# Hybrid HGRN2 and gated delta rule layer on one core: the place of two delta-rule operations in VectorE's program and of the convolution's Silu in ScalarE's

**Profiler page.** How to read it: one execution, slowest core, us unless ns; L and a number is a source line. 1 busy time by engine, 2 the same in 40 slices (tenths; PEclk the granted TensorE clock), 3 DMA queues, 4 the chain that set the end, 5 groups by cost and what they waited for, 6 DMA issues and landing times. The chain is left out here.

```text
span 689.8 us, 13133 instructions
## 1 busy us (share of the span) xinstructions
PE 671.6 (97%) x4585; PEld 641.3 (93%) x4585; DVE 406.0 (59%) x983; ACT 324.2 (47%) x918; POOL 364.8 (53%) x575
## 2 busy tenths in 40 slices
PE   6999999999999999999999999999999999999995
PEld 4799999999999999989999999899999998888884
DVE  7736446278782372687833635878426157856266
ACT  6644441646654416456545254556452354242333
POOL 4446433358782343477824243778442558866324
PEclk9899999999999999999999999999999999999998
DMA  8735233321214347432648332013253324212014
GB/s 276 71 41 88 19 47 75 36 32 32 38 33 63 56 74 37 22 27 34 40 57 72 69 44 31 6 36 51 55 93 137 90 77 176 85 55 85 1 61 183
DMA packets 64005, 44.96 MB, mean 65 GB/s; under 512 B 17447, under 2 KB 59045, under 8 KB 63941
## 3 DMA queue, kind: packets, MB, share of 16 engines
q1 hardware_dynamic: 63764, 43.81, 36.0%
q10 hardware_dynamic: 176, 0.33, 0.1%
HBM read 35.88 MB, written 7.65 MB: 63 GB/s over the span
## 5 line engine op out<-in xcount | busy, mean ns | idle before, releaser
L283 PE MATMUL proj<-uTh,w_high 128*128 128x352 f32 (+4 forms) x768 | 262.3, 341 | 0.0
L283 PE MATMUL proj<-uTh,w_low 128*128 128x352 f32 (+4 forms) x768 | 245.9, 320 | 0.0
L283 PE MATMUL proj<-uTl,w_high 128*128 128x352 f32 (+4 forms) x768 | 245.5, 320 | 0.0
L283 PEld LDWEIGHTS proj<-uTh,w_high 128*128 128x128 f32 x768 | 145.2, 189 | 0.2
L283 PEld LDWEIGHTS proj<-uTl,w_high 128*128 128x128 f32 x768 | 145.2, 189 | 0.0
L283 PEld LDWEIGHTS proj<-uTh,w_low 128*128 128x128 f32 x768 | 144.4, 188 | 0.0
L326 POOL TENSOR_TENSOR w_low<-w_raw,w_high 128x256 fp32r<-128x256 f32 (+1 forms) x48 | 70.2, 1472 | 46.6 <-DVE decay L379 27.3
L1355 POOL TENSOR_TENSOR level_k<-hg_k,f_suffix 128x64 f32<-128x64 f32 (+1 forms) x144 | 62.1, 451 | 12.2 <-PE mix L1846 6.2
L1684 DVE SCALAR_TENSOR_TENSOR conv_out<-conv_in,hg_taps,conv_out 128x352 f32<-128x352 f32 (+2 forms) x81 | 57.9, 715 | 0.0
L1365 POOL TENSOR_TENSOR f_suffix<-f_suffix,f_prefix 128x192 f32<-128x192 f32 (+2 forms) x84 | 47.9, 570 | 18.8 <-DVE f_prefix L1629 4.8
L194 POOL TENSOR_SCALAR gd_ss<-gd_ss 128x3 f32<-128x3 f32 (+1 forms) x28 | 7.2, 258 | 69.1 <-ACT gd_sq L2088 38.5
(11 more groups left out here) (333 smaller groups left out, 1417.0 us busy)
## 6 DMA issues: line engine op xcount, KB each, us to landing
w_raw<-in_w_in SPq DMA_DIRECT2D x32, 512.0 KB, 8.5
x_tile<-in_x SPq DMA_DIRECT2D x8, 512.0 KB, 8.8
w_raw<-y_scratch SPq DMA_DIRECT2D x8, 384.0 KB, 4.1
decay<-gamma_scratch SPq DMA_DIRECT2D x4, 576.0 KB, 3.8
landing<-in_w_out SPq DMA_DIRECT2D x4, 512.0 KB, 7.7
landing<-in_x SPq DMA_DIRECT2D x3, 512.0 KB, 7.5
out_y<-landing SPq DMA_DIRECT2D x3, 512.0 KB, 2.6
y_scratch<-gd_y SPq DMA_DIRECT2D x6, 192.0 KB, 1.9
```

The lines of the kernel that those rows point to most:

```text
L283: last = pe.matmul(acc[:, 0:tw], w[j % 2][:, k, :], u[:, k, t0:t0 + tw], start=(k == 0 and i == 0), stop=(k == KT - 1 and i == 2))
```

**Timings so far.**

| | before |
|---|---|
| median of 3 runs | 690.31 us (689.39 to 690.49) |
| profiled execution: time, span | 691.43 us, 689.8 us |
| PE busy | 671.6 us, 97% of the span |
| VectorE (DVE) busy | 406.0 us, 59% |
| ScalarE (ACT) busy | 324.2 us, 47% |
| GpSimd (POOL) busy | 364.8 us, 53% |
| TensorE clock granted, mean | 0.992 of full speed |

**Computes.**

```python
u = rmsnorm(h, norm_w)
proj = u @ w_in                            # 4 heads of 128 for each of the two mixers
q, k, logf, v = ...                        # HGRN2: silu, sigmoid gates with a lower bound
y_hg = gated_rmsnorm(hgrn2(q, k, v, logf), hg_z)
qkv  = silu(causal_conv(gd_qkv, conv_w))   # 4 taps for each channel
# gated delta rule, chunk by chunk: solve, u = U - W S, o = q S + (q k) u,
# S = exp(g_last) S + k^T u
y_gd = gated_rmsnorm(gated_delta(qkv, g, beta), gd_z)
out  = rmsnorm(h + concat(y_hg, y_gd) @ w_out)
```

**Change tried.** Two places move, and no operation is added or removed. In group 0, at levels 5 and 6, VectorE does the delta rule's operation of that step (the update of `gd_state` after chunk 1 at level 5, `gd_r` of chunk 2 at level 6) ahead of the convolution tap and the merge of scores, in all four heads. In the phases that carry the convolution, which are those of the first three heads, ScalarE no longer does the Silu of piece n-1 straight behind the first tap of piece n; it puts it on a list and does it two steps later, after the delta rule's operation of that step and ahead of the step's pieces.

```diff
-        casts = []
+        casts, late, takes = [], [], [0]
+
+        def late_silu(act, now):
+
+            if late and late[0][0] <= now:
+                silu_piece(act, late.pop(0)[1])
...
                 if idx:
-                    silu_piece(act, idx - 1)
+                    late.append((takes[0] + 2, idx - 1))
...
                 if g == 0:
-                    silu_piece(act, idx - 1)
+                    late.append((takes[0] + 2, idx - 1))
...
+        PAST_FIRST = {(0, 5), (0, 6)}
         EARLY_U = visit[("ty", 0)]
...
                     past_act(EARLY_U + 1)
+                takes[0] += 1
+                late_silu(act, takes[0])
                 if casts:
...
             for idx in tail[:-1]:
+                late_silu(act, late[0][0] if late else 0)
                 take_gd(act, idx)
+            late_silu(act, late[0][0] if late else 0)
             normalise(NG - 1)
...
                     level(g, i)
+                    if (g, i) in PAST_FIRST:
+                        past_dve(visit[("gram", g, i)])
                     if i:
                         follow(steps.index(("gram", g, i)) - 1)
...
                     merge(g, i)
-                    past_dve(visit[("gram", g, i)])
+                    if (g, i) not in PAST_FIRST:
+                        past_dve(visit[("gram", g, i)])
```

**Estimate beforehand.** The prediction took TensorE to bound the kernel; 1.5 us from the visible part (gd_u waits) plus 0.3 us from VectorE gave about 1.8 us, or 0.26%, so 688.5 us, between 686.6 and 690.9.

**After the run.** The kernel now needs 0.57% less time.

| | before | after |
|---|---|---|
| median | 690.09 us (689.29 to 690.49, 6 runs) | 685.55 us (685.16 to 688.35, 6 runs) |
| ratio | 1 | 0.9943, 95% interval 0.993 to 0.9956 |
| span of the profiled execution | 689.8 us | 683.9 us |

A forecast was written before the change was run, and what follows sets the result against it.

The forecast's parts named there:

- TensorE bounds the kernel, and only its gaps can be won.: Where the change acts: PE busy 14.95 of 15.00 us and 15.75 of 16.00 us, so only its gaps can be won.
- Only gaps in PE can be won, and those of the delta rule's chain are 3.6 us over the whole span.: PE gaps over the whole span: 1.8 us for gd_u, 1.3 us for gd_r, 0.5 us for gd_o, 3.6 us together.
- I let only the waits for `gd_u` count double: Short stalls hide under a matmul's modelled duration; this was estimated to double the five gd_u gaps' worth at best.
- VectorE's part is worth about 0.3 us, since it touches two levels of one group.: Two levels of one group in each head: about 0.3 us counted of the 1.3 + 0.5 us VectorE gaps.
- The Silu two steps later takes most of the 1.8 us of waits for `gd_u`.: ScalarE's 14.2 us standing before Silus mostly goes, with most of the 1.8 us gd_u waits; 1.5 us counted.
- The strongest way to the other side was that the early update of `gd_state` holds up the scan and makes TensorE wait for `level_q`.: Group 0, two levels, four heads: 0.5 us each, 4 us new waits, about 692.5 us; slower by over 0.2%: chance 0.16.

**Why the prediction was wrong.**

The main cause of the measured 4.5 us (690.09 to 685.55 us) is an order on VectorE that kept TensorE waiting in the first three heads: with VectorE's two moves alone the kernel went from 689.94 to 687.47 us. At level 6 of group 0 the short operation that forms `gd_r` (0.34 us), for which TensorE's solve of chunk 2 waits, stood behind a convolution tap of up to 1.12 us and a merge of 0.28 us. With `gd_r` alone put back there, the kernel lost 2.6 us of the 4.5 us (688.17 us). The later Silu is the second cause: by itself it took the kernel from 689.94 to 687.93 us, because `gd_u` had stood behind a Silu that waited for the last tap. The intervals of these two part changes overlap (ratios 0.9946 to 0.9976 and 0.9963 to 0.9985); that VectorE's part is the larger rests on their traces, in which the start of each matmul was set beside the start of the same matmul in the kernel before: by these matmul starts VectorE's part gains 2.7 us and the Silu's 2.1 us.

- *TensorE bounds the kernel, and only its gaps can be won.* Right: PE is busy for 15.00 of 15.00 us in group 0 of head 0 after, where 14.95 us stood before, and no other engine's busy time moved by more than 1.4 us.
- *Only gaps in PE can be won, and those of the delta rule's chain are 3.6 us over the whole span.* Too small. These were the idle times of matmuls (PE), whose ends are modelled. The weight loads (PEld) of the same instructions show the stall nearly whole: 0.72 us where PE shows 0.56 us at the solve in head 1, and 0.66 us where PE shows 0.47 us at the apply; the matmul starts there gained 0.72 and 0.63 us. Over the whole span the weight loads show 6.2 us of these waits, 2.9 us of them for `gd_u` where PE shows 1.8 us. With one GpSimd product put behind VectorE's as well, 4.8 us came back by matmul starts, more than the supposed 3.6 us. I let only the waits for `gd_u` count double, and that at best, and left the waits for VectorE as they stood.
- *VectorE's part is worth about 0.3 us, since it touches two levels of one group.* This is the step that failed. VectorE's part alone gained 2.5 us (689.94 to 687.47 us), 2.7 us by matmul starts. I divided a sum over the whole span by the number of levels touched, instead of looking where the waits lay. Two of the three waits that make up the 1.3 us for `gd_r` stand exactly at level 6 of group 0, in heads 1 and 2, and their removal gained 0.74 to 0.80 us each; the waits ahead of the ask of chunk 2 stand behind level 5, and there 0.31 to 0.56 us was gained in each of three heads. The weight loads of the kernel before show at just these places 0.24, 0.49 and 0.41 us (ask) and 0.15, 0.72 and 0.73 us (solve), 2.7 us together, so the size could have been read from the trace of before.
- *The Silu two steps later takes most of the 1.8 us of waits for `gd_u`.* Right in mechanism, and somewhat small in size: 1.5 us forecast, 2.0 us measured with that part alone. ScalarE's 14.2 us of standing ahead of the Silus shrank to 0.6 us, and PE's waits for `gd_u` vanished.
- *The strongest way to the other side was that the early update of `gd_state` holds up the scan and makes TensorE wait for `level_q`.* It did not come: no wait of PE for `level_q` stands in the kernel after. A smaller thing of that kind did. In two heads GpSimd's `f_suffix` product now starts 25 ns ahead of VectorE's `level_q`, three levels in a row; `level_q` takes 0.78 to 0.87 us there, 0.36 us in the head where it starts first, and the state of chunk 3 comes late by so much that TensorE loses 0.95 us in each of the two heads. With GpSimd's first product held until VectorE's was done, these two losses fell to 0.21 and 0.22 us.

So the signs were right, but the two parts were weighed the wrong way round, and the time fell below the range that the small weight of VectorE's part had set.

**What to carry to other kernels.**

Where the bounding engine is nearly full, find each of its few waits in the trace, with chunk and step, before sizing a change of order; a share of the total over all steps says nothing about the steps that are touched. Read such a stall from the weight loads, or from matmul starts set beside their counterparts, since a matmul's shown idle time left out nearly a quarter of it here (0.56 of 0.72 us). On an engine that runs in order, put the short operation that releases the bounding engine ahead of the long ones that release nobody soon, and do it for the whole chain: the state update moved without `gd_r` won 1.36 us at one turn, and 1.45 us was lost at the next, where `gd_r` stayed behind the tap.

**What the runs showed of the hardware.**

The same `level_q` product on VectorE (128 x 192, two inputs in SBUF) took 0.36 us where it started before GpSimd's `f_suffix` product, and 0.78 to 0.87 us where it started 25 ns after it; GpSimd's product took 0.60 to 0.68 us by the profile, whose spans on GpSimd are rough, where it came first. Which of them came first was decided by some 0.1 us: at the first of the three levels VectorE was ahead by 0.10 us in the kernel before, and behind by 0.02 us in the kernel after. There it repeated itself at the next two levels, where GpSimd had stood waiting for VectorE's `f_prefix` (0.33 and 0.59 us in head 1), which both products read, so that both started on its end. The Trainium skill, on its page "SBUF — State Buffer", section "Who interferes with whom", says that the issue order decides which of the two engines is blocked, and that a VectorE instruction with two SBUF inputs contends with a GpSimd instruction that reads SBUF. The traces agree on the order: putting VectorE first took `level_q` from 0.87 to 0.36 us at the place where the wait was added. They do not show that the later one stands for the whole of the other: `level_q` ended 0.21 us after the recorded end of `f_suffix`, less than its own 0.36 us.
